# A written-out order for latent attention on every engine, its query rope on VectorE, and the up-projection's long matmuls grouped

### What is the reference?

```python
def mla_shared_kv(h, ...):
    hn = rmsnorm(h, kv_in_norm)
    c_kv = rmsnorm(hn @ w_dkv, ckv_norm)                      # 512 features
    k_rope = rope(rmsnorm(hn @ w_kr, k_rope_norm), positions) # 64, shared by the heads
    k_nope = rmsnorm((c_kv @ w_uk).reshape(b, s, 16, 128), k_nope_norm)
    v = (c_kv @ w_uv).reshape(b, s, 16, 128)

def mla_mixer(hn, ...):
    c_q = rmsnorm(hn @ w_dq, cq_norm)
    q = (c_q @ w_uq).reshape(b, s, 16, 192)
    q_nope = rmsnorm(q[..., :128], q_nope_norm)
    q_rope = rope(rmsnorm(q[..., 128:], q_rope_norm), positions)
    # softmax of (q_nope k_nope + q_rope k_rope) * 192 ** -0.5, causal by chunks of 64 tokens
    return chunk_causal_attention(q_nope, q_rope, k_nope, k_rope, v) @ w_o

def sq_relu_mlp(hn, w1, w2):
    return jnp.square(jax.nn.relu(hn @ w1)) @ w2
```

### What was edited?

The attention stage gets an order written out step by step for ScalarE, VectorE and TensorE, with half chunks on TensorE between all head steps. The rope of the queries goes from GpSimd to VectorE and ahead of the root: GpSimd makes four tables of gain times cosine or sine once, VectorE rotates with them and scales by the root afterwards. The softmax scale moves into the scaled queries, so that the maxima need two operations and not three. The roots of the two query norms are one call. The first quad's low-rank queries are normalised and turned earlier. In the up-projection, the eight long matmuls of a chunk come first and its eight short ones behind them.

```diff
 # GpSimd
+            ga, gb = (bc[:, 3, c:c + HALF].unsqueeze(1).to_broadcast([P, NT, HALF]) for c in (0, HALF))
+            for t, (g, v) in zip(table, ((ga, cos), (gb, sin), (gb, cos), (ga, sin))):
+                last = pool.tensor_tensor(t, v[:, :, :], g, ALU.mult)
+            last.then_inc(S["rope_g"], 1)
-                root(small[:, 16:24], NOPE, small[:, 48:56]).then_inc(S["qrs"], 1)
-                own(root(small[:, 32:40], ROPE, small[:, 64:72]))
-                own(pool.tensor_tensor(qr, qr, small[:, 64:72]..., ALU.mult))
-                own(pool.tensor_tensor(qr, qr, bc[:, 3]..., ALU.mult))
+                root(small[:, 16:32], None, small[:, 48:64]).then_inc(S["qrs"], 1)
                 pool.wait_ge(S["st"], 2 * i + 2)
-                (root of the keys, then the rotation of q: six tensor_tensor)
+                root(small[:, 32:40], NOPE, small[:, 64:72]).then_inc(S["qrs"], 1)
 # VectorE
-            jobs[7].append(normal_cq)
+            jobs[4].append(normal_cq)
+            def q_rotated():
+                a, b = q4[:, :, :, NOPE:NOPE + HALF], q4[:, :, :, NOPE + HALF:QH]
+                ca, sb_, cb, sa = (spread(v) for v in table)
+                dve.tensor_tensor(qrp4[:, :, :, 0:HALF], a, ca, ALU.mult)
+                dve.tensor_tensor(qrp4[:, :, :, HALF:ROPE], b, cb, ALU.mult)
+                dve.tensor_tensor(b, b, sb_, ALU.mult)
+                own(dve.tensor_tensor(a, a, sa, ALU.mult))
+                dve.tensor_tensor(qrp4[:, :, :, 0:HALF], qrp4[:, :, :, 0:HALF], b, ALU.subtract)
+                own(dve.tensor_tensor(qrp4[:, :, :, HALF:ROPE], qrp4[:, :, :, HALF:ROPE], a, ALU.add))
+            def r_scaled():
+                v = qrp[:, :, 0:ROPE]
+                signal(dve.scalar_tensor_tensor(v, v, SCALE, small[:, 56:64]..., ALU.mult, ALU.mult), "qrot")
 ...
-                    dve.tensor_reduce(small[:, b:b + 1], mid[j % 2][:, 0:P], AX.X, ALU.max)
-                    own(dve.tensor_reduce(small[:, b + 1:b + 2], mid[j % 2][:, P:3 * P], AX.X, ALU.max))
-                    signal(dve.tensor_scalar(small[:, b + 2:b + 4], small[:, b:b + 2], -SCALE, None, ALU.mult), "mx")
+                dve.tensor_reduce(small[:, b + 2:b + 3], mid[j % 2][:, 0:P], AX.X, ALU.max, negate=True)
+                signal(dve.tensor_reduce(small[:, b + 3:b + 4], mid[j % 2][:, P:3 * P], AX.X, ALU.max, negate=True), "mx")
 ...
+            for i in (1, 2):
+                if i == 2:
+                    rests(2)
+                maxima(0)
+                rests(1)
+                probabilities(0)
+                maxima(1)
+                rests(1)
+                probabilities(1)
+                maxima(2)
+                rests(1)
+                probabilities(2)
+                q_sums()
+                out_lo(i, 0)
+                rests(1)
+                q_rotated()
+                rests(1)
 ...
 # TensorE, up-projection
                             for k in range(2):
-                                wh, wl = (v[:, g % SPL, k, P * f:P * f + P] for v in (w_hi, w_lo))
-                                pe.matmul(dst, wh, xa_both[:, 2 * n + k].rearrange("p a t -> p (a t)"),
+                                pe.matmul(dst, w_hi[:, g % SPL, k, P * f:P * f + P],
                                           xa_both[:, 2 * n + k].rearrange("p a t -> p (a t)"),
                                           start=n == 0 and k == 0, stop=False)
-                                mm = pe.matmul(dst[:, 0:TOK], wl, xa_both[:, 2 * n + k, 0],
-                                               start=False, stop=n == 7 and k == 1)
+                        for f in range(4):
+                            dst = halves[(pp[0] + "M", "T" + pp[1])[j % 2][f // 2]][:, f % 2]
+                            for k in range(2):
+                                mm = pe.matmul(dst[:, 0:TOK], w_lo[:, g % SPL, k, P * f:P * f + P],
+                                               xa_both[:, 2 * n + k, 0], start=False, stop=n == 7 and k == 1)
 # TensorE, attention
-            unit(xa, "A", "ev", {1: [turn_h(2, 0)], 3: [turn_h(3, 0)], 6: [turn_c(0)]}, needs(2))
+            unit(xa, "A", "ev", {1: [turn_h(2, 0)], 3: [turn_h(3, 0)], 5: [turn_c(0)]}, needs(2))
 ...
+                turn_probabilities(0)
+                fill(next(plan))
+                scores(i, 2)
+                fill(next(plan))
+                weigh(i, 0)
+                fill(next(plan))
 ...
-            attend(0, heads(), (2, 2, 2, 2, 2, 1, 1, 1, 1, 1, 0, 1, 0))
-            beside_one = (2, 2, 2, 2, 2, 2, 1, 2, 2, 2, 2, 2, 1)
-            for i in (1, 2):
-                attend(i, chain(heads(), out_rows(range(0, 4, 2), (2 * i - 2, 2 * i - 1))), beside_one)
-            attend(3, out_rows(range(4, 12, 2), range(NB)), (3, 3, 3, 3, 3, 2, 2, 2, 2, 2, 2, 2, 3))
+            attend(0, (1, 2, 1, 1, 1, 1, 1, 1, 1, 1, 1, 1, 1, 1, 1))
+            attend(1, (1, 2, 2, 1, 2, 1, 2, 1, 2, 1, 2, 1, 2, 2, 2))
+            attend(2, (1, 2, 2, 1, 2, 1, 2, 1, 2, 1, 2, 1, 2, 2, 2))
+            attend(3, (2, 2, 2, 2, 2, 2, 2, 2, 2, 2, 2, 2, 2, 2, 2))
+            fill(3)
```

More of the change, by code:

```diff
@@ L197, in trunk_kernel @@
         kr_tm, krp = part(NT, ROPE), part(NT, P)
-        krow_t = sqf[0:ROPE, 0, 0:TOK]
+        krow_t = prob_t[0:ROPE, 0:TOK]
         ksq = sqf[:, :, 0:512]
+        table = [part(NT, HALF) for _ in range(4)]
         acc_a, acc_b = [ctx.enter_context(nc.psum_tensor(f"acc_{n}", [P, 2, 512], F32)) for n in "ab"]
@@ L854, in take_c @@
                 return job
[L856 to L873, removed]
             unit({0: [act_hi(tiles(xa, 0))], 2: [act_hi(tiles(xa, 1))],
@@ L878, in _, with splits, squared, q_first @@
             start = w.k["G"]
[L879 to L890, removed]
+            def splits(n):
+                for _ in range(n):
+                    split(Q2 if w.k["G"] - start in SHORT else 512)
+            def squared(dst, src, sums_read):
+                act.wait_ge(S["ev"], w.now("ev"))
+                if sums_read:
+                    act.wait_ge(S["st"], sums_read)
+                w.tick("hs")
+                act.activation(dst, src, ACT.Square).then_inc(S["hs"], 1)
+            def q_first(i, pair, chunks):
+                take(lambda t: qf[:, t, 0:512], pair, "ev", late=chunks)(start)
+            def q_second(i, pair, chunks):
+                take(lambda t: qf[:, t, 512:512 + Q2], pair, "ev", late=chunks)(start)
+            def q_squares(i):
+                squared(sqf, qf, 2 * i)
+            def keys(i, chunks):
+                take(lambda t: ktm[:, t], "A", "ev", late=chunks)(start)
+            def k_squares(i):
+                squared(ksq, ktm[:, :, :], 2 * i + 1)
+            def values(i, chunks):
+                take(lambda t: vtm[i % 2][:, t], "B", "ev", late=chunks)(start)
             def copied(dst, gain):
@@ L908, in prob_copy @@
             def prob_copy():
-                act.wait_ge(S["Tpt"], w.at("Tpt", w.tick("Tpt") + 1))
+                act.wait_ge(S["Tpt"], w.tick("Tpt") + 1)
                 w.tick("ptc")
                 act.activation(prob_t, tflat[:, 0:3 * P], ACT.Copy).then_inc(S["ptc"], 1)
[L913 to L934, removed]
+            def out_hi(i, j):
+                act_hi(ya[0][:, i * QUAD + j:i * QUAD + j + 1], tflat[:, 512:512 + TOK], "To")()
+            act_hi(tiles(ya, 3))()
+            splits(2)
+            take_c(lambda t: sq_sb[:, t], "A", 2)(start)
+            splits(2)
+            act.activation(small[:, 95:96], ident[:, 0:1], ACT.Exp)
+            take_narrow(krow_t, "B", 1)(start)
@@ L935, in _ @@
+            splits(1)
+            act_hi(tiles(xa, 1))()
+            take_c(lambda t: kr_tm[:, t], None, 4)(start)
+            splits(1)
+            q_first(0, "A", 3)
+            splits(2)
+            q_second(0, "B", 5)
+            splits(1)
+            q_squares(0)
             act.wait_ge(S["Tkr"], 1)
             act.activation(kr_t, tflat[:, 0:TOK], ACT.Copy).then_inc(S["krt"], 1)
[L937 to L940, removed]
@@ new lines, in _ @@
+            keys(0, 7)
+            splits(1)
+            k_squares(0)
+            splits(1)
+            q_copy()
+            values(0, 9)
+            r_copy()
+            splits(2)
+            k_copy()
+            exps(0)
+            splits(1)
+            q_first(1, "A", 11)
+            exps(1)
+            prob_copy()
+            splits(1)
+            exps(2)
+            out_hi(0, 0)
+            splits(1)
+            prob_copy()
+            q_second(1, "B", 13)
+            q_squares(1)
@@ new lines, in _ @@
+            exps(3)
+            splits(1)
+            out_hi(0, 1)
+            prob_copy()
+            keys(1, 15)
+            out_hi(0, 2)
+            splits(1)
+            prob_copy()
+            k_squares(1)
+            splits(1)
+            out_hi(0, 3)
+            for i in (1, 2):
+                first = 17 + 12 * (i - 1)
+                if i == 1:
+                    q_copy()
```

(300 more changed lines are left out.)

229 lines of the change are left out of this document (75 added, 154 removed).

### What did one profiled run look like?

How to read it: one execution, slowest core, us unless ns; L and a number is a source line. 1 busy time by engine, 2 the same in 40 slices (tenths; PEclk the granted TensorE clock), 3 DMA queues, 4 the chain that set the end, 5 groups by cost and what they waited for, 6 DMA issues and landing times.

```text
span 2663.1 us, 32739 instructions
## 1 busy us (share of the span) xinstructions
PE 2609.0 (98%) x12923; PEld 2188.1 (82%) x12923; DVE 1619.5 (61%) x1847; ACT 1260.8 (47%) x1504; POOL 127.6 (5%) x247
## 2 busy tenths in 40 slices
PE   8999999999999999999999997999999999999998
PEld 7888888887788888888888876878888888888886
DVE  6667777776765555555555665656555555555654
ACT  5554555554444443443444545645444434434453
POOL 1010000000000000000000005220000000000000
PEclk9999999999999999999999999999999999999999
DMA  7565556555566666666665543445666666666653
GB/s 235 183 209 175 172 187 196 188 182 166 155 190 193 190 186 194 189 190 191 188 194 178 180 141 103 139 130 182 190 194 189 186 197 184 191 194 183 193 180 121
DMA packets 251853, 479.86 MB, mean 180 GB/s; under 512 B 20024, under 2 KB 22832, under 8 KB 251728
## 3 DMA queue, kind: packets, MB, share of 16 engines
q1 hardware_dynamic: 246704, 464.76, 57.1%
q0 software_dynamic: 3232, 10.67, 1.3%
q10 hardware_dynamic: 1792, 2.69, 0.3%
HBM read 475.90 MB, written 2.16 MB: 180 GB/s over the span
## 4 chain that ended last, share of the span: by engine, by line
PE 91%; DVE 3%; issue 3%; ACT 2%; POOL 1%; DMA 0%; ACTq 0%; POOLq 0%; DVEq 0%
PE acc_b L1449 10%; PE acc_b L1451 10%; PE acc_b L1450 10%; PE acc_a L1449 10%; PE acc_a L1451 10%; PE acc_a L1450 10%; PE acc_a L1644 4%; PE tp L1644 4%; PE mid L1644 4%; PE acc_b L1644 4%; PE acc_a L1646 2%; PE tp L1646 2%; PE acc_b L1646 2%; PE mid L1646 2%; PE tp L1496 2%
## 5 line engine op out<-in xcount | busy, mean ns | idle before, releaser
L980 DVE TENSOR_TENSOR w_lo<-raw,w_hi 128x1024 fp32r<-128x1024 f32 x890 | 1081.8, 1221 | 934.5 <-ACT w_hi L583 934.3
L583 ACT ACTIVATE w_hi<-raw 128x1024 fp32r<-128x1024 f32 x890 | 933.0, 1054 | 1124.6 <-PE acc_b L1451 410.1
L1449 PE MATMUL acc_b<-w_hi,ya_hi 128*128 128x512 f32 (+1 forms) x768 | 302.0, 393 | 10.1 <-DVE w_lo L980 6.9
L1451 PE MATMUL acc_b<-w_hi,ya_lo 128*128 128x512 f32 (+1 forms) x768 | 297.5, 387 | 0.0
L1450 PE MATMUL acc_b<-w_lo,ya_hi 128*128 128x512 f32 (+1 forms) x768 | 297.4, 387 | 0.0
L1449 PE MATMUL acc_a<-w_hi,ya_hi 128*128 128x512 f32 x736 | 290.0, 394 | 2.3 <-DVE w_lo L980 2.2
L1451 PE MATMUL acc_a<-w_hi,ya_lo 128*128 128x512 f32 x736 | 286.8, 390 | 0.0
L1450 PE MATMUL acc_a<-w_lo,ya_hi 128*128 128x512 f32 x736 | 286.6, 389 | 0.0
L1449 PE MATMUL acc_a<-w_hi,xa 128*128 128x512 f32 x512 | 202.2, 395 | 2.3 <-ACT scratch L602 2.0
L1451 PE MATMUL acc_a<-w_hi,xa 128*128 128x512 f32 x512 | 199.6, 390 | 0.0
L1450 PE MATMUL acc_a<-w_lo,xa 128*128 128x512 f32 x512 | 199.4, 389 | 0.0
(11 more groups left out here) (284 smaller groups left out, 3699.4 us busy)
## 6 DMA issues: line engine op xcount, KB each, us to landing
raw<-in_mlp_w SPq DMA_DIRECT2D x512, 512.0 KB, 3.7
raw<-in_ssm_in_w SPq DMA_DIRECT2D x161, 512.0 KB, 4.4
raw<-in_ssm_out_w SPq DMA_DIRECT2D x64, 512.0 KB, 4.4
raw<-in_ple_gate_w SPq DMA_DIRECT2D x64, 512.0 KB, 4.1
raw<-in_mla_out_w SPq DMA_DIRECT2D x32, 512.0 KB, 4.1
scratch<-cumulative POOLq DMA_DIRECT2D x16, 512.0 KB, 6.2
raw<-in_ple_proj_w SPq DMA_DIRECT2D x8, 512.0 KB, 4.2
raw<-in_w_dq SPq DMA_DIRECT2D x8, 512.0 KB, 3.8
```

The costliest lines, as they stand in the source:

```text
L583: act.activation(w_hi[:, g % SPL, :, 0:cols], raw[:, g % RAW, :, 0:cols], ACT.Copy)\
L980: dve.tensor_tensor(w_lo[:, g % SPL, :, 0:cols], raw[:, g % RAW, :, 0:cols], w_hi[:, g % SPL, :, 0:cols].bitcast(F32), ALU.subtract).then_ ...
L1449: pe.matmul(dst, xh, wh, start=first and k == 0, stop=False)
L1451: mm = pe.matmul(dst, xl, wh, start=False, stop=last and k == 1)
```

### How fast was the old version?

| | |
|---|---|
| Median of 3 runs | 2663.08 us (2660.3 to 2667.21) |
| The profiled execution's own time | 2664.7 us |
| Span of the profile | 2663.1 us |
| Granted TensorE clock, mean | 0.997 |
| TensorE busy | 2609.0 us, 98% |
| VectorE busy | 1619.5 us, 61% |
| ScalarE busy | 1260.8 us, 47% |
| GpSimd busy | 127.6 us, 5% |

### What did the forecast say?

The prediction took TensorE to bound the kernel: 2663 - 12 (attention waits) + 2 (switches given back) - 3 (grouping) = 2650 us, with a range of 2638 to 2662 us.

### What happened to the run time?

Run time went down by 1.0%.

| | before | after |
|---|---|---|
| Median | 2664.09 us (4 runs, 2660.3 to 2667.21) | 2638.12 us (4 runs, 2636.5 to 2639.71) |
| Ratio, 95% interval | | 0.9900 (0.9887 to 0.9912) |
| Span of the profile | 2663.1 us | 2634.9 us |
| TensorE, VectorE, GpSimd busy | 2609.0, 1619.5, 127.6 us | 2595.7, 1623.1, 91.0 us |

The account below looks back on a forecast made before the run.

Parts of the forecast that it names:

- the attention's term: Attention stage, 1595 to 1800 us: rope on VectorE and half chunks behind steps cover some two thirds of TensorE's waits, minus 12 us.
- giveback: Attention on TensorE: more half chunks split scores, weighing and transposes; each switch costs 0.1 to 0.2 us, about 2 us back.
- The share: Attention stage: some two thirds of TensorE's waits, out of 19.4 us idle, would be covered, minus 12 us.
- The forecast's mechanism: Attention stage on TensorE: a half chunk of about 2.8 us behind each step covers the waits.
- The price of a wait: Attention stage: TensorE's 19.4 us of idle time is all that a new order there can win.
- VectorE had room: Attention stage: VectorE, busy for only 122 of the 205 us, can take the rope.
- Its rival: Attention: VectorE's 3.4 us more per quad delays low planes, TensorE waits, about 2675 us; chance of slower by over 0.3%: 0.10.
- The wait for GpSimd: Attention's first quad: a transpose on TensorE waits for GpSimd's rope chain, 3.0 us of the idle time.
- Grouping: Up-projections: a long and short matmul pair falls from 0.353 to 0.351 us over 2,048 pairs, 4 us, taken as 3.

### Why was the prediction wrong?

The forecast was 2650 us, 13 us faster; measured were 2638.12 against 2664.09 us, 26 us faster. The direction held; the attention's term was half of what it had to be.

**The main cause.** The written-out order, with the rope on VectorE inside it, takes nearly all of TensorE's waits out of the attention stage: its idle time there falls from 19.4 to 3.9 us, and the stage from 251.4 to 231.6 us. That is 19.8 of the 25 us that the profiles give to changed code. The two parts belong together, as the attention stage of four kernels shows beside that of the kernel before (251.4 us):

| order of attention | query rope | attention, us |
|---|---|---|
| old | VectorE | 250.2 |
| new | GpSimd, behind the keys' root as before | 250.9 |
| new | GpSimd, ahead of the keys' root | 239.3 |
| new | VectorE (the change) | 231.6 |

So the move alone gives 1.2 us (a new stretch at half clock behind one wait took up to 1.7 us of it), and the new order alone 0.5 us, or 12.0 us once the rope has a better place in GpSimd's queue. Inside the new order the move from that place gives another 239.3 - 231.6 = 7.7 us. "New order" stands here for all that the change does to the attention apart from the move, with the two-operation maxima and the earlier start of the low-rank queries in it; which part of it takes how many of the waits away was tested for two of its steps only (below).

**The step that failed** is the attention's term: "some two thirds of the waits: minus 12 us", with its giveback of 2 us, 10 net against 19.8 measured. Three things in it were mis-sized.

- The share. 15.5 of 19.4 us of idle time went, 80%, and what is left stands in the opening, ahead of or in the first quad. (Waits for a low plane were nine before, of 6.6 us, and not six of 5.1 us as the forecast had it; it counted three of them among the rest.) The forecast's mechanism was a half chunk behind each step. With the weighing and the scores joined again as in the old order, twice in each quad, three waits and 2.9 us came back, so at this place the mechanism holds; at the others it is argued from the waits that are gone. With the low-rank queries normalised late again the medians were the same and the traces differ by 1.3 us.
- The price of a wait. The forecast counted idle time as the profile prints it, and said that 19.4 us was all there was to win. Before, 17 waits had 19.2 us of idle time and cost about 22.5 us by the distances of the starts, 0.2 us more each; after, 4 waits had 3.9 us and cost 4.5. So some 2.7 us of the gain stand in busy time, which fell by 4.2 us in all, from 231.96 to 227.77 us for the same matmuls.
- The giveback. "Each switch costs TensorE 0.1 to 0.2 us" fits a single switch: in the kernel before, the first long matmul behind a head's scores is followed by the next after 0.43 us (1638.06 to 1638.49 us) where the pace is 0.23 us. But the starts that follow no wait did not lose more than before: of the 19.8 us, 18.0 lie at waits, and the rest, some 1.7 us, was won between them. More places for chunks did not mean more lost time, and the 2 us never came.

**VectorE had room**, as the forecast said. Its rival was that the moved rope, 3.4 us more for VectorE in each quad, makes the low planes late and TensorE wait for them. That would be 13.6 us more, but VectorE's busy time in the stage rose only from 153.6 to 157.2 us. The maxima lost their third operation (16 of 0.17 us), and VectorE's other work ran faster once GpSimd was quiet: its low planes took 1.26 us on average in the attention before and 1.22 us after, and the softmax's scaling of 128x256 took 0.44 and 0.35 us. Both went to the same 1.22 and 0.35 us with the rope moved in the old order, so it is not the new order that does this. In the old order the rival was real on a small scale: there the moved rope made one wait for a low plane grow from 0.9 to 3.1 us. The rival's price was also added up wrongly: with the gain of 12 us gone, 25 waits of 1 us give 2662 + 25 = 2687 us and not 2675 us.

**The wait for GpSimd** was sized at its 3.0 us. In the new order it would have been larger. TensorE comes to the rope's transposes sooner, and with the rope on GpSimd ahead of the keys' root it waited 3.9 us there, with the clock at half for part of the following work, in all 7.7 us of the stage (added up at the end of this document). A wait's size in the old order is not its price in the new one.

**Grouping** was sized at 3 us, and is 5.4 us by the traces (4.8 us by the medians). The reason given was sound, that a pair of a long and a short matmul of the up-projection costs 0.353 us in turns and 0.351 us grouped, but the grouped pair costs 0.348 to 0.349 us: its long starts are 0.230 us apart and its short ones 0.119 us on average, where the forecast took 0.231 and 0.120 us from another stage. Nor is the old pair the same everywhere: 0.347 us in the first block of 256 pairs of each MLP and 0.353 us in the other three. With the pairs put back to alternate the old values came back block by block, and the attention took 231.65 us. Why alternation costs 0.006 us a pair more in six of eight blocks was not settled.

The other 3.1 us between the two profiles lie ahead of all changed code and are none of the change's doing.

### What carries over to other kernels?

When an engine that bounds a kernel waits at many small places, ask of a new order whether every head step gets work behind it on every queue; if it does, most of the waits can go (80% of the idle time here), each with about 0.2 us on top of its printed idle time. Moving a chain to a faster engine and reordering the queues can be worth more together than each alone: here 1.2 us for the move in the old order and 7.7 us or more in the new one. When a chain is tried on another engine, or left where it is under a new order, its place in that engine's queue must be chosen first; the keys' root and the wait for the keys' sums ahead of the rope, with the half clock behind the longer waits, cost 11.6 us here (2656.98 against 2645.40 us).

### What did the runs show of the hardware?

**GpSimd and VectorE slow each other.** Two timelines of the kernel before, in the first quad. VectorE, which begins a low plane as GpSimd ends a root, and goes on beside GpSimd's rope:

```profile
1620.48 1.22 DVE L980 TENSOR_TENSOR w_lo<-raw,w_hi 128x1024 fp32r<-128x1024 f32 x1 [4.35 <-ACT w_hi L583]
1621.63 1.75 DVE L1343 TENSOR_TENSOR scratch<-scratch,small 128x1024 f32<-128x1024 f32 x1
1623.30 1.75 DVE L980 TENSOR_TENSOR w_lo<-raw,w_hi 128x1024 fp32r<-128x1024 f32 x1
```

and GpSimd's rope at the same time:

```profile
1623.94 1.70 POOL L558 TENSOR_TENSOR scratch<-scratch,sin 128x256 f32<-128x256 f32 x1
1625.60 0.71 POOL L559 TENSOR_TENSOR scratch<-scratch,sin 128x256 f32<-128x256 f32 x1
```

Beside the rope, VectorE's two operations take 1.75 us each, where the low plane takes 1.22 us on average in the MLP. GpSimd's 128x256 product takes 1.70 us beside them and 0.71 us once VectorE is done. On VectorE the same product takes 0.42 us in the changed kernel. The Trainium skill, GPSIMD Engine Reference, section Specifications, says that GpSimd's SBUF interfaces are shared with VectorE, with contention where VectorE's instruction has two SBUF inputs. The trace agrees: both of VectorE's operations have two inputs in SBUF and took 1.75 us.

**A wait of some microseconds can cost clock.** These are windows around stretches at a lower granted clock (the third value from the end of a line): in the kernel before, behind the last quad's wait of 2.7 us for a low plane; in the changed kernel, behind its wait of 2.4 us; and with the rope on GpSimd ahead of the keys' root, from the end of a wait of 3.4 us on:

```profile
1779.00:1784.00 5.00, 4.77 (x14) 3.79 (x15) 3.06 (x6) 0.28 (x1) 0.00 (x0) 0.66 0.57 171
```

```profile
1594.00:1598.00 4.00, 3.86 (x11) 3.12 (x12) 0.00 (x0) 1.58 (x7) 1.08 (x3) 0.57 0.11 38
```

```profile
1621.00:1629.00 8.00, 6.91 (x25) 5.86 (x26) 1.92 (x2) 1.78 (x3) 3.05 (x4) 0.57 0.28 93
```

With the rope on GpSimd behind the keys' root, TensorE stood idle 7.1 us up to 1625.9 us, and the granted clock of 1619 to 1631 us was 0.58, with 1.00 on both sides. Not every such wait does it: behind the wait of 3.0 us for GpSimd in the kernel before, the clock stayed at 1.00:

```profile
1628.00:1636.00 8.00, 8.00 (x55) 7.29 (x55) 2.16 (x3) 4.93 (x7) 0.00 (x0) 1.00 0.11 36
```

The clock has two levels, 2.4 and 1.2 GHz. Read as a mixture of them, 0.58 over 12 us is 10 us at 1.2 GHz. The Trainium skill, TensorE: Matmul & The Clock Gate, section What's actually happening, has these two levels, the lower one for an idle engine. The trace agrees so far as the stretches named here follow idle time. Part of the 7.7 us between the rope's two engines is this clock. An estimate from the third window: 0.57 over 8 us is 6.9 us at half, 1.1 us of them still in the wait, so the work behind it lost some 2.9 us. With the 3.9 us of the two waits, and 0.9 us more at another wait of the opening (1.4 against 0.5 us), that makes up the 7.7 us.
